# GpSimd's part of a chunk's dt x step waits for VectorE's two products

**Profile.** One profiled execution on the slowest core, in us unless ns is written; L12 is line 12 of the kernel. 1 busy time (PEld: TensorE's weight loads), 2 busy tenths in 40 slices (PEclk: granted clock), 3 DMA queues, 4 the chain that ended last, 5 costly groups with the idle time before them and its releaser, 6 DMA issues.

```text
span 1427.3 us, 25319 instructions; the slowest of 8 cores (1418.6 to 1427.3 us)
## 1 busy us (share of the span) xinstructions
PE 1357.3 (95%) x7789; PEld 721.6 (51%) x7789; DVE 861.6 (60%) x1613; ACT 539.1 (38%) x1263; POOL 383.3 (27%) x512
## 2 busy tenths in 40 slices
PE   4999999899989999999889998999999999999996
PEld 1344444344456566665445444444454565665664
DVE  1444454456678766776855656767677554454656
ACT  2301001567643234335667654243333432203025
POOL 0010010110334454443610434545444220000002
PEclk9999999899999999999999999999999999999998
DMA  8863543375688866563456863766663433634523
GB/s 192 214 101 61 82 65 64 66 155 135 171 196 229 205 121 123 127 131 90 93 150 154 189 144 59 172 127 123 149 136 65 78 69 55 115 65 88 113 58 133
DMA packets 107953, 173.60 MB, mean 122 GB/s; under 512 B 26392, under 2 KB 63280, under 8 KB 107824
## 3 DMA queue, kind: packets, MB, share of 16 engines
q0 software_dynamic: 26784, 86.16, 37.0%
q1 hardware_dynamic: 81040, 85.84, 19.6%
HBM read 219.95 MB, written 38.16 MB: 181 GB/s over the span
## 4 chain that ended last, share of the span: by engine, by line
PE 79%; DVE 7%; issue 4%; ACT 4%; DMA 4%; POOL 1%; SPq 1%; DVEq 0%; ACTq 0%; POOLq 0%
PE pd L934 78%; DMA b_x<-xT 2%; DVE b_xn L1455 2%; ACT b_buf L1198 1%; DVE b_buf L1455 1%; DMA b_ST<-st_ssd 1%; ACT L1198 1%; DVE b_x L1455 1%; DMA zg_t<-b_buf 1%; DVE b_gT L1452 0%; DVE b_xdt L1452 0%; ACT b_rstd L1198 0%; PE pd L1145 0%; SPq L1984 0%; DVE b_gT L1455 0%
## 5 line engine op out<-in xcount | busy, mean ns | idle before, releaser
L934 PE MATMUL pd<-b_xn,b_ring 128*128 128x384 bf16 (+2 forms) x4040 | 779.3, 351 | 22.8 <-DVE b_xn L1455 15.7
L934 PEld LDWEIGHTS pd<-b_xn,b_ring 128*128 128x128 bf16 (+1 forms) x4040 | 393.5, 98 | 378.9 <-issue 49.9
L934 PE MATMUL pd<-b_gT,b_ring 128*128 128x384 bf16 (+2 forms) x1800 | 336.9, 346 | 1.4 <-DVE b_x L1455 0.7
L1198 ACT ACTIVATE b_buf<-pd 128x384 f32<-128x384 f32 (+1 forms) x268 | 143.3, 538 | 492.1 <-PE pd L934 457.6
L1455 DVE SCALAR_TENSOR_TENSOR b_buf<-b_buf,pd 128x384 f32<-128x384 f32 (+1 forms) x220 | 133.5, 607 | 286.1 <-ACT b_buf L1198 285.9
L1727 POOL DMA_DIRECT2D b_ring<-wst x186 | 104.3, 561 | 678.9 <-PE pd L934 637.4
L934 PEld LDWEIGHTS pd<-b_gT,b_ring 128*128 128x128 bf16 x1800 | 174.4, 99 | 148.9 <-issue 6.1
L1455 DVE SCALAR_TENSOR_TENSOR b_x<-pd,b_x 128x384 f32<-128x384 f32 (+2 forms) x328 | 190.6, 596 | 73.5 <-PE pd L934 72.3
L1452 DVE TENSOR_TENSOR b_gT<-b_buf,pd 128x384 bf16<-128x384 f32 (+1 forms) x220 | 133.4, 606 | 38.0 <-PE pd L934 29.7
L1455 DVE SCALAR_TENSOR_TENSOR b_xn<-b_x,b_pv,b_rstd 128x384 bf16<-128x384 f32 (+1 forms) x92 | 82.8, 930 | 27.4 <-ACT b_rstd L1198 26.0
L934 PE MATMUL pd<-b_ring,b_xn 128*128 128x512 bf16 x408 | 96.7, 386 | 0.5 <-DVE b_x L1455 0.5
(11 more groups left out here) (159 smaller groups left out, 1075.6 us busy)
## 6 DMA issues: line engine op xcount, KB each, us to landing
b_ring<-wst POOLq DMA_DIRECT2D x120, 512.0 KB, 6.8
b_ring<-wst POOLq DMA_DIRECT2D x32, 384.0 KB, 6.1
b_ring<-wst POOLq DMA_DIRECT2D x32, 320.0 KB, 5.0
b_bca<-acum_t SPq DMA_DIRECT2D x17, 512.0 KB, 8.3
zg_t<-b_buf SPq DMA_DIRECT2D x28, 256.0 KB, 4.1
b_qkb<-qkb_t SPq DMA_DIRECT2D x17, 384.0 KB, 6.1
b_x<-xT SPq DMA_DIRECT2D x3, 1536.0 KB, 17.4
b_xc<-xc_t SPq DMA_DIRECT2D x17, 256.0 KB, 4.7
```

What stands on the lines that cost most here:

```text
L934: return e.matmul(out, lhsT=lhsT, rhs=rhs, start=start, stop=stop)
L1198: return e.activation(out=out, in_=in_, func=func, **kw)
```

**Starting point.**

- median of 3 runs: 1432.27 us
- lowest and highest run: 1428.62 and 1566.02 us
- time of the profiled execution: 1428.85 us
- its span on the slowest core (core 1): 1427.3 us
- spans of the 8 cores: 1418.6 to 1427.3 us
- granted TensorE clock of the cores: 0.984 to 0.989
- PE busy: 1357.3 us (95%)
- DVE busy: 861.6 us (60%)
- ACT busy: 539.1 us (38%)
- POOL busy: 383.3 us (27%)

**Computes.**

```python
def step(s, inp):
    xc, dtc, bc, cc = inp
    acum = jnp.cumsum(dtc * a, axis=1)
    ...
    xdt = xc * dtc[..., None]                                  # dt x
    scores = jnp.einsum('bihn,bjhn->bijh', cc, bc) * decay
    y = (jnp.einsum('bijh,bjhp->bihp', scores, xdt)
         + jnp.einsum('bihn,bhpn->bihp', cc, s) * jnp.exp(acum)[..., None])
    to_end = jnp.exp(acum[:, -1:, :] - acum)
    s_new = (s * jnp.exp(acum[:, -1, :])[:, :, None, None]     # decayed state
             + jnp.einsum('bjhn,bjhp->bhpn', bc * to_end[..., None], xdt))
    return s_new, y
...
y = y + d_skip.astype(f32)[:, None] * xh                       # skip term
y = y.reshape(bsz, l, D_SSD) * jax.nn.silu(z.astype(f32))
```

**Patch.** GpSimd gets one more wait at the head of its part of the step xd: the semaphore `xdtw`, which VectorE raises when it has finished the weighted form of dt x of the same chunk. It applies to all 17 chunks.

```diff
                 def xd(p):
+                    at.wait_ge("xdtw", p + 1)
                     at.wait_ge("tz", 2 * p - 1)
                     at.wait_ge("xsb", 2 * p + 1)
                     if p == 0:
```

**Effect.** New time over old: 0.9958, so close to no change.

The kernel takes 1423.86 us with the change (median of 6 runs, 1422.84 at the least), against 1431.08 us before it (median of 6 runs). The ratio of the times is 0.9958, with a 95% interval of 0.9946 to 0.9969. By the ratio that is 6.0 us less, between 4.4 and 7.7; the two medians lie 7.2 us apart. One run of each kernel (1473.65 and 1566.02 us) was disturbed, with a lower clock on one die, and is left out of the ratio, not of the medians.

A forecast was written before the change was run, and what follows sets the result against it. The prediction took TensorE, busy for 95% of the span, as the bound. Gains of -1.8 and -1.2 us (-3.0 at most) and a +1 us cost gave -2 us net: 1428 us, range 1423 to 1434.

The forecast's parts named there:

- the overlap that the prediction named: VectorE's dt x and GpSimd's product on the same x slow each other when both read SBUF; the change removes this.
- The term for the last chunk, -1.8 us: At 1087 us TensorE waits 1.79 us for the stretched dt x; with GpSimd behind, this wait should go: about -1.8 us.
- its small waits: Six TensorE waits for the two VectorE products, 2.4 us of the 8.2 us, expected to give half.
- The term for the other waits, -1.2 us: The rest of TensorE's 8.2 us for the two products, 2.4 us in six waits, may give half: -1.2 us.
- The largest wait, 4.02 us: TensorE's wait where dt x has normal length but comes late on VectorE through other work; stays or shrinks by some tenths.
- the +1 us of the prediction: Cost of GpSimd's three normalised tiles moving from 856.33 to about 866 us, where they overlap VectorE's own: +1 us.
- The way to the slower side: GpSimd's moved products hit VectorE's SBUF-only products or hold the state's sum 2 us in 16 chunks: 1464 us; over 2% slower: 0.02.

**Why the prediction was right, and where it was off.**

The time was said to fall by 2 us, to 1428 us, within 1423 to 1434; it fell by 6.0 us by the ratio, and the median is 1423.86. The direction, the change of less than 2% and the mechanism held. The size was a third of what came, and the time lies at the edge of the range.

**The main cause** is the overlap that the prediction named: VectorE's products with both inputs in SBUF are held up while GpSimd's product on x and its state decay run, and TensorE waits for them. In the last chunk, at 1087 us, dt x took 2.92 us before and 0.68 us after, TensorE waited 1.79 + 0.41 us before and not at all after. With the new wait in the last chunk alone the kernel already went from 1431.1 to 1426.9 us; with it in every chunk but the last, to 1427.1 us, and there dt x of the last chunk took 2.91 us again. These partial gains are uncertain by about 1.8 us each. With dt x read from PSUM and GpSimd's queue left as it was, dt x took 0.68 us beside the same GpSimd product. The Trainium skill (SBUF — State Buffer, Who interferes with whom) states the same rule: a VectorE instruction with two SBUF inputs contends with a GpSimd instruction that reads SBUF. It calls the shared port pair an exclusive lock, and has the order of issue decide who is blocked. The trace agrees with the lock: dt x ended at 1090.30, 0.6 us after GpSimd's second product had ended at 1089.69, as though it had only begun then. It does not agree with the order, as far as recorded starts tell it: dt x started at 1087.38, 0.27 us ahead of GpSimd's first product at 1087.65, and waited out both products all the same.

**The term for the last chunk, -1.8 us, was mis-sized.** It took TensorE's wait for dt x alone. The interval up to that chunk's state sum shrank by 2.46 us on every core: a second wait there, 0.41 us for the weighted form, which the prediction had among its small waits, went too, and 0.26 us more that stand in neither wait. And the term left out what a wait does to TensorE behind it: on 6 of 8 cores of the profile of before, the granted clock fell from 2.4 to 1.2 GHz for 3.41 us, so that 15 matmuls took 5.08 instead of 3.40 us, which is 1.69 us more. With the change there is no wait and no fall. That a wait alone can do this was shown by three extra VectorE products ahead of dt x, with nothing overlapping: TensorE waited 1.95 us on every core, and behind it came, on one core of 8, the same fall and the same 5.08 us. No other fall stands between 870 and 1390 us in any of the eight profiles, so this one is hardly chance. The fall could be read in the trace of before, in the granted clock of 1092 to 1096 us. The Trainium skill (TensorE: Matmul & The Clock Gate, What's actually happening) has the clock gated by TensorE's recent activity, watched in a window that runs free of the kernel, so that where a change falls differs from run to run. The counts agree that it differs: 6 and 4 of 8 cores in two profiles of one kernel, with the same waits to 0.1 us.

**The term for the other waits, -1.2 us, was right for the waits and too small for the time.** The prediction took as its premise that only TensorE's waits for the two products, 8.2 us, can be gained. The six small ones among them, 2.4 us, gave the 1.2 us that it said (one at 892 us grew from 0.56 to 0.87). But time was gained elsewhere too: at 663 us TensorE had no such wait, and the stream still came 0.65 us ahead when the weighted form went from 1.35 to 0.69 us. Counted by place, those at 663, 708, 1031 and 1059 us gave 0.65 + 0.96 + 0.37 = 2.0 us. Half of it came from a place where dt x was of normal length. There GpSimd's two products had held up four normalised tiles of VectorE ahead of it (5.22 us before, 2.41 after). The prediction looked only at how long dt x itself took, and not at who else stood beside the products that were moved.

**The largest wait, 4.02 us, was said to stay or shrink by some tenths.** It shrank to 3.19 us, by 0.83 us, because two normalised tiles of VectorE ahead of dt x went from 2.23 to 1.41 us. Of the 0.83 us 0.2 were kept. The three normalised tiles pushed back on GpSimd, from 856 to 866 us, did run beside VectorE's and cost part of this 0.83 us, as was said. A cost of its own, the +1 us of the prediction, was not there: the place as a whole did not lose. Of the three terms this is the one with the wrong sign. By place, the miss of 4 us is made up of it (1.2 us), the clock (1.3), the rest of the last chunk (0.7) and the other waits (0.8).

**The way to the slower side**, GpSimd's delay holding the state's sum in every chunk, 1464 us, did not come: 7 of the 15 intervals between the state sums of successive chunks are the same to 0.01 us before and after. It showed once, on every core, in the chunk at 892 us, where VectorE's state sum waited 0.37 us for GpSimd's decayed state. GpSimd waits 99.9 us in all for VectorE's products. ScalarE's waits for GpSimd's b_t rose from 13.2 to 21.3 us, but TensorE has no wait that GpSimd ended in either profile.

The sum, by place: 0.65 + 0.96 + 0.2 + 0.37 + 2.46 = 4.6 us on every core, and 1.69 us on 6 of 8, on average 1.3 us; together 5.9 us beside 6.0 measured. That it fits so well is partly luck: the measured figure has an interval of 4.4 to 7.7 us, the places with no common sign are left out, and the clock's 1.3 us come from one profile. In the second profile of the same kernel the fall came on 4 of 8 cores, which would be 0.8 us. How much of it is in the timed runs, and in the slowest core of each, stays open.

**What to carry to other kernels.**

When two engines slow each other, let the one that nobody waits for begin after the one on the path: here a wait on a semaphore that existed already, without any instruction changed, was enough for 6.0 us. Look for products whose longest duration is far above their median, and for everything else that runs beside the work you would move, since it gains or loses too. Price a wait of TensorE of about 2 us not by its length alone, but with the granted clock of the stretch behind it.

**What the runs showed of the hardware that was not expected.**

- The clock fall after TensorE's wait varies from core to core and from run to run: with the same waits (1.8 + 0.4 us) it came on 6, 4, 2 and 3 of 8 cores in four profiles, each time for 3.41 us and 1.69 us of loss. With a single wait of 1.3 us it came on none of 8.
- A VectorE product caught by GpSimd lost more than one GpSimd instruction: dt x waited out two in a row (1.05 and 1.04 us), though it was recorded as started 0.27 us ahead of the first, and got in only ahead of the third, which then took 1.11 us where it takes 0.60 alone. At 664 us the weighted form got in behind the first of the two and took 1.35 us.
- Taking one product out of the overlap handed the delay to the next one: with dt x read from PSUM, its weighted form went from 0.92 to 2.13 us in the last chunk and from 1.35 to 2.38 us in the one at 663 us.
